# Feature-major inputs, states and outputs in place of turns on TensorE, in a two-layer streaming encoder

**Profile.** One profiled execution on the slowest core, in us unless ns is written; L12 is line 12 of the kernel. 1 busy time (PEld: TensorE's weight loads), 2 busy tenths in 40 slices (PEclk: granted clock), 3 DMA queues, 4 the chain that ended last, 5 costly groups with the idle time before them and its releaser, 6 DMA issues.

```text
span 3048.8 us, 58140 instructions; the slowest of 8 cores (3031.9 to 3048.8 us)
## 1 busy us (share of the span) xinstructions
PE 2838.3 (93%) x15590; PEld 1340.6 (44%) x15590; DVE 1920.7 (63%) x4137; ACT 1582.1 (52%) x3371; POOL 1456.0 (48%) x1649
## 2 busy tenths in 40 slices
PE   4789898889999999999999999999999999999997
PEld 2344434334444444444444444444444444444443
DVE  3487466486484766757575675757476575757572
ACT  1465264365463746545464755546374654536462
POOL 1365364265263645545363544536264553626362
PEclk7799999999999999999999999999999999999998
DMA  9398754797844535454554645454554645354353
GB/s 187 93 209 194 166 169 115 162 200 182 224 148 138 191 123 166 128 156 140 162 162 125 199 136 155 138 152 139 151 176 128 198 137 153 132 150 143 109 175 110
DMA packets 157023, 474.04 MB, mean 155 GB/s; under 512 B 17880, under 2 KB 20390, under 8 KB 156582
## 3 DMA queue, kind: packets, MB, share of 16 engines
q1 hardware_dynamic: 141990, 422.74, 43.5%
q0 software_dynamic: 14720, 47.59, 10.4%
HBM read 452.71 MB, written 65.12 MB: 170 GB/s over the span
## 4 chain that ended last, share of the span: by engine, by line
PE 65%; DVE 10%; issue 9%; DMA 6%; ACT 6%; POOL 4%; DVEq 0%; SPq 0%; ACTq 0%; POOLq 0%
PE psb L813 24%; PE psb L845 16%; PE psb L652 9%; PE psb L794 7%; PE psb L689 2%; POOL sq L1438 2%; DVE cc L1396 2%; POOL act L1438 1%; DMA im_d<-wsF 1%; ACT cc L860 1%; DVE cc L1392 1%; DMA y_p<-scr 1%; ACT Pn L860 1%; DVE ast L1327 1%; PE psb L638 1%
## 5 line engine op out<-in xcount | busy, mean ns | idle before, releaser
L813 PE MATMUL psb<-hnF,wsF 128*128 128x512 bf16 x5376 | 1216.2, 381 | 23.6 <-DVE fhalo L1402 10.2
L813 PEld LDWEIGHTS psb<-hnF,wsF 128*128 128x128 bf16 x5376 | 518.7, 98 | 655.8 <-issue 65.5
L860 ACT ACTIVATE cc<-psb,coltS 128x512 f32<-128x512 f32 x704 | 477.6, 689 | 568.0 <-PE psb L813 445.4
L845 PE MATMUL psb<-act,wsF 128*128 128x512 bf16 x2816 | 662.3, 383 | 13.4 <-DMA wsF<-wd 9.4
L1438 POOL TENSOR_TENSOR cc<-cc,ct 128x511 f32<-128x511 f32 x352 | 447.3, 1271 | 187.6 <-DVE fhalo L1402 117.5
L1438 POOL TENSOR_TENSOR act<-cc 128x512 bf16<-128x512 f32 x352 | 463.6, 1319 | 0.1
L845 PEld LDWEIGHTS psb<-act,wsF 128*128 128x128 bf16 x2816 | 265.5, 98 | 322.9 <-issue 34.8
L652 PE MATMUL psb<-hnM,wsM 128*128 128x512 bf16 x1608 | 378.3, 381 | 9.8 <-ACT stg L860 3.8
L1392 DVE SCALAR_TENSOR_TENSOR cc<-psb,coltS,cc 128x511 f32<-128x511 f32 x352 | 262.2, 745 | 189.1 <-ACT cc L860 189.0
L1396 DVE SCALAR_TENSOR_TENSOR cc<-psb,coltS,cc 128x510 f32<-128x510 f32 x352 | 261.1, 742 | 53.5 <-ACT ct L860 52.3
L1394 DVE SCALAR_TENSOR_TENSOR cc<-psb,coltS,cc 128x510 f32<-128x510 f32 x352 | 263.3, 748 | 37.7 <-DVE cc L1392 1.4
(11 more groups left out here) (231 smaller groups left out, 3222.9 us busy)
## 6 DMA issues: line engine op xcount, KB each, us to landing
wsF<-im_u SPq DMA_DIRECT2D x308, 512.0 KB, 4.1
wsM<-im_m SPq DMA_DIRECT2D x168, 512.0 KB, 4.1
wsF<-im_d SPq DMA_DIRECT2D x224, 352.0 KB, 3.1
wsF<-wu POOLq DMA_DIRECT2D x44, 512.0 KB, 8.5
im_u<-wsF SPq DMA_DIRECT2D x44, 512.0 KB, 7.5
y_p<-scr SPq DMA_DIRECT2D x64, 256.0 KB, 2.8
io<-x_p SPq DMA_DIRECT2D x56, 256.0 KB, 6.7
wsF<-wd POOLq DMA_DIRECT2D x32, 352.0 KB, 7.3
```

Source lines behind the costliest of these rows:

```text
L813: ins = e.matmul(b[:, p.sm * h * 256:p.sm * h * 256 + n], lhsT=wt[:, o:o + 128], rhs=p.hnF[:, k, 0:n], start=k == 0, stop=k == 7)
L845: ins = e.matmul(b[:, 0:n], lhsT=wt[:, k * 128:(k + 1) * 128], rhs=p.act[:, half * HK + k, 0:n], start=half == 0 and k == 0, stop=half == ...
L860: return self.e.activation(out=out, in_=in_, func=func, **kw)
```

**Old kernel.**

- measured time: 3052.35 us, median of 2 runs (3051.22 to 3053.47)
- profiled execution: 3050.3 us, span 3048.8 us (core 3, the slowest; the others 3031.9 to 3047.6)
- TensorE matmul busy, clock granted: 2838.3 us, 93%; 0.974 on average
- VectorE, ScalarE, GpSimd busy: 1920.7 us (63%), 1582.1 us (52%), 1456.0 us (48%)
- FFN up matmuls (L813), 128x512: 5376, 1216.2 us busy
- the three tap instructions of VectorE (L1392 to L1396): 742 to 748 ns each, 352 of each
- the two halo copies of VectorE (L1401, L1402): 150 ns each
- GpSimd add of two 128x512 fp32: 1267 to 1271 ns
- waited ahead of the turns of x (L591): 12.1 us for the sample's x, 7.0 us for x from `io`, 7.2 us for x in `cc` at the start
- column table landed, in the chain of waits: 24.6 us after the start
- DMA busy in the first fortieth of the span: 9 tenths, 187 GB/s

**Computes.**

```python
D_MODEL, BATCH, SEQ, DEPTH, DEC_BATCH, DEC_SEQ = 1024, 16, 2048, 2, 8, 32
def rmsnorm(x, g):
    y = x * lax.rsqrt(jnp.mean(x * x, axis=-1, keepdims=True) + 1e-6)
    return y * g
def trunk_layer(x, lp, pos0, past):
    z = rmsnorm(x, lp['g_mix']) @ lp['w_in']            # 1024 -> 2048, split in q k v | conv | gMLP | pool
    ...                                                # window attention, gated conv, gMLP, trailing pools
    x = x + jnp.concatenate([o_attn, o_conv, o_gmlp, o_pool], axis=-1) @ lp['w_out']
    up = rmsnorm(x, lp['g_ffn']) @ lp['w_up']           # 1024 -> 5632
    up, ffn_state = causal_dwconv(up, ffn_past, lp['ffn_conv_w'])   # 3 taps in time
    gate, val = jnp.split(up, 2, axis=-1)
    return x + (jax.nn.silu(gate) * val) @ lp['w_down'], states     # 2816 -> 1024
def reference(...):                                    # prompt (no past) and sample (with past)
    for l in range(DEPTH):
        x, st = trunk_layer(x, lp[l], pos0, past[l])
    return rmsnorm(x, g_final), states                  # the states of k, v, conv, pool and ffn are outputs too
```

**Change tried.** The host now gives x as blocks of 128 features x 8 groups x 512 tokens, and the states feature-major; y and the state outputs leave in the same way and are turned on the host. x is loaded by DMA straight into `xT`, group by group, as soon as the final norm has made its product of the same group of the unit that was there. All transposes of TensorE for input, states and outputs go, and so do ScalarE's copies from PSUM to `xT`. The final norm is done like the others: squares by ScalarE and partial sums by GpSimd, seven adds a unit, in the down slots of the stage that finishes the unit (the last at the next up slot 0), one 128x512 matmul with ones, Ln and Exp on ScalarE, eight products on VectorE in up slots 0 to 3 into a ring of four tiles, and eight stores. At the start a few waits between table loads are gone as well.

```diff
     def slot_up(self, s, j, mp, fp, op):
 
-        if op and 1 <= j < 5:
-            self.fin_y(op[0], j - 1)
-        if len(op) > 1 and j == 5:
-            self.fin_y(op[1], 0)
-        if op and j < 4:
-            self.fin_rs(op[0], j)
-        if len(op) > 1 and j == 4:
-            self.fin_rs(op[1], 0)
+        if j == 0:
+            for p in op:
+                self.fin_sq(p, 7)
         if fp:
             if len(fp) > 1 and j:
                 self.up(fp[1], j - 1)
             self.f_load(s, j + 3)
             self.up(fp[0], j)
             self.f_store(s, j)
-        if mp and mp[0].l == 0 and 1 <= j < 5:
-            self.load_turn(mp[0], j - 1)
+        if op and j == 0:
+            self.fin_sum(op[0])
+            self.fin_rs(op[0])
         if op and j < 4:
-            self.fin_turn(op[0], j)
-            self.fin_sq(op[0], j)
+            self.fin_y(op[0], 2 * j)
+            self.fin_y(op[0], 2 * j + 1)
+        if op and 1 <= j < 5:
+            for c in (2 * j - 2, 2 * j - 1):
+                self.fin_store(op[0], c)
+                if mp:
+                    self.x_load(mp[0], c)
         if len(op) > 1 and j == 4:
-            self.fin_turn(op[1], 0)
-            self.fin_sq(op[1], 0)
-        if mp and mp[0].l == 0 and 1 <= j < 5:
-            self.load(mp[0], j - 1)
-            if s:
-                self.io_load(s, j)
+            self.fin_sum(op[1])
+            self.fin_rs(op[1])
+            for c in range(8):
+                self.fin_y(op[1], c)
+        if len(op) > 1 and j == 5:
+            self.fin_store(op[1], 7)
         if not mp:
             return
         main, both = mp[0], len(mp) > 1
-        if s == 0 and j == 4:
-            self.load_turn(mp[1], 0)
-            self.load(mp[1], 0)
-        if s in (0, 2) and j == 5:
...
         if fp:
             for p in fp:
                 self.down(p, d)
-                if p.last and d == 2:
-                    self.state_out("f", p)
                 if p.last and d == 4:
                     self.state_save("f", p)
             self.f_store(s, NUT + d)
+        if fp and fp[0].l == 1 and d % 2 and d >= 3:
+            for p in fp:
+                self.fin_sq(p, (d - 3) // 2)
         if not mp:
             return
         main, both = mp[0], len(mp) > 1
+        if s == 0 and d == 8:
+            for c in range(8):
+                self.x_load(self.c.parts[1][0], c)
...
-    def load_turn(self, p, tb):
-        e, s = self.e, self.s
-        for half in range(2):
-            st = self.c.stage(p, tb, half)
-            e.wait_ge(*self.c.staged(p, tb, half))
-            b = self.bank("m", ("ld", p.u, p.x, tb, half), s.act_mix.at("ld", p.u, p.x, tb, half))
-            for c4 in range(4):
-                ins = e.transpose(out=b[:, c4 * 128:c4 * 128 + p.nt], in_=st[0:p.nt, c4 * 128:(c4 + 1) * 128], identity=self.m["ident"][0:p.nt, 0:p.nt])
-            ins.then_inc(*s.pe_mix.inc("ld", p.u, p.x, tb, half))
...
-    def state_turn(self, kind, p, src, rows):
-        b = self.bank("m", ("so", kind) + p.id, self.s.act_state.at(kind, *p.id))
-        self.e.transpose(out=b[0:rows, 0:128], in_=src, identity=self.m["ident"][:, :]).then_inc(*self.s.pe_state.inc(kind, *p.id))
...
-    def fin_turn(self, p, tb):
+    def fin_sum(self, p):
         e, s = self.e, self.s
-        for half in range(2):
-            e.wait_ge(*s.dve_x.at("dn", *p.id, half * 4 + 3))
-            b = self.bank("m", ("fin",) + p.id + (tb, half), s.dve_fin.at("y", *p.id, tb, half), s.act_fin.at("sq", *p.id, tb, half))
-            for c4 in range(4):
-                ins = e.transpose(out=b[0:p.nt, c4 * 128:(c4 + 1) * 128], in_=p.xT[:, half * 4 + c4, tb * 128:tb * 128 + p.nt], identity=self.m["ident"][:, :])
-            ins.then_inc(*s.pe_fin.inc(*p.id, tb, half))
+        b = self.bank("m", ("norm", "Y") + p.id, s.dve_fin.at("y", *p.id, 7))
+        e.wait_ge(*s.pool_fin.at("acc", *p.id, 7))
+        e.matmul(b[:, 0:p.n], lhsT=self.m["ones"][:, :], rhs=self.c.ring["sq"].buf("Y", *p.id, 0)[:, 0:p.n], start=True, stop=True).then_inc(*s.pe_norm.inc("Y", *p.id, 0))
...
-    def load(self, p, tb):
-        s = self.s
-        for half in range(2):
-            self.e.wait_ge(*s.pe_mix.at("ld", p.u, p.x, tb, half))
-            if not p.sm and p.u >= 2:
-                self.e.wait_ge(*s.pe_fin.at(p.i - 2, 0, tb, half))
-            i_ = self.ps("ld", p.u, p.x, tb, half)[:].rearrange("p (c t) -> p c t", c=4)[:, :, 0:p.nt]
-            self.act(p.xT[:, half * 4:half * 4 + 4, tb * 128:tb * 128 + p.nt], i_, AF.Copy).then_inc(*s.act_mix.inc("ld", p.u, p.x, tb, half))
...
-        if k == 0 and kind == "M" and self.c.fin_in(p.i):
-            e.wait_ge(*s.act_fin.at("sq", *self.c.fin_in(p.i), 1))
+        if k == 0 and kind == "M" and self.c.fin_in(p):
+            e.wait_ge(*s.pool_fin.at("acc", *self.c.fin_in(p), 7))
         for z in range(2):
             i, c = 2 * (k % 2) + z, 2 * k + z
             if kind == "F":
                 e.wait_ge(*s.dve_x.at("wo", *p.id, c))
             elif p.l == 1:
                 e.wait_ge(*s.dve_x.at("dn", p.i - 2, p.x, c))
-            elif k == 0 and z == 0:
-                e.wait_ge(*s.act_mix.at("ld", p.u, p.x, p.nb - 1, 0))
-            elif k == 2 and z == 0:
-                e.wait_ge(*s.act_mix.at("ld", p.u, p.x, p.nb - 1, 1))
+            else:
+                e.wait_ge(*self.c.x_landed(p, c))
...
-    def fin_sq(self, p, tb):
-        e, s, m, nt = self.e, self.s, self.m, p.nt
-        f = self.c.ring["fin"]
-        ss, r = f.buf(*p.id, tb)
-        if f.before(*p.id, tb):
-            e.wait_ge(*s.dve_fin.at("y", *f.before(*p.id, tb), 1))
-        e.wait_ge(*s.pe_mix.at("P1", min(p.i + 1, NST - 1), 0))
-        for half in range(2):
-            e.wait_ge(*s.pe_fin.at(*p.id, tb, half))
-            if self.c.y_before(p, tb):
-                e.wait_ge(*s.act_fin.at("sq", *self.c.y_before(p, tb), half))
-            b = self.ps("fin", *p.id, tb, half)
-            self.act(self.c.parts[0][0].hnM[0:nt, 6 + half, :], b[0:nt, 0:512], AF.Square, scale=D ** -0.5, accum_out=ss[0:nt, half:half + 1]).then_inc(*s.act_fin.inc("sq", *p.id, tb, half))
+    def fin_sq(self, p, c):
+        e, s = self.e, self.s
+        if c == 0:
+            e.wait_ge(*s.pe_mix.at("P1", *(p.id if p.sm else (min(p.i + 1, NST - 1), 0))))
+        if c >= 2:
+            e.wait_ge(*s.pool_fin.at("acc", *p.id, max(c - 2, 1)))
+        e.wait_ge(*s.dve_x.at("dn", *p.id, c))
+        self.act(self.c.fin_part(p, c % 2), p.xT[:, c, 0:p.n], AF.Square, scale=D ** -0.5).then_inc(*s.act_fin.inc("sq", *p.id, c))
+
+    def fin_rs(self, p):
+        e, s, n = self.e, self.s, p.n
+        b = self.ps("norm", "Y", *p.id)
+        e.wait_ge(*s.pe_norm.at("Y", *p.id, 0))
+        self.act(b[:, 0:n], b[:, 0:n], AF.Ln, bias=self.m["colt"][:, C_EPS:C_EPS + 1], scale=1.0).then_inc(*s.act_fin.inc("ln", *p.id))
+        e.wait_ge(*s.act_fin.at("ln", *p.id))
+        self.act(b[:, 0:n], b[:, 0:n], AF.Exp, scale=-0.5).then_inc(*s.act_fin.inc("rs", *p.id))
...
-    def fin_y(self, p, tb):
-        e, s, m, nt = self.e, self.s, self.m, p.nt
-        ss, r = self.c.ring["fin"].buf(*p.id, tb)
-        e.wait_ge(*s.pool_fin.at("r", *p.id, tb))
-        for half in range(2):
-            before = self.c.y_before(p, tb)
-            if before:
-                e.wait_ge(*s.st_y[half].at(*before, half))
-            e.scalar_tensor_tensor(out=m["SC"][3 + half][0:nt, 0:512], in0=self.ps("fin", *p.id, tb, half)[0:nt, 0:512], scalar=r[0:nt, 0:1],
-                                   in1=m["bct"][0:nt, 1024 + half * 512:1536 + half * 512], op0=ALU.mult, op1=ALU.mult).then_inc(*s.dve_fin.inc("y", *p.id, tb, half))
+    def fin_y(self, p, c):
+        e, s, m, n = self.e, self.s, self.m, p.n
+        if c == 0:
+            e.wait_ge(*s.act_fin.at("rs", *p.id))
+        if p.sm:
+            out = m["ys"][:, c, :]
+        else:
+            ring = self.c.ring["yb"]
+            if ring.before(*p.id, c):
+                e.wait_ge(*s.st_y[ring.slot(*p.id, c)].at(*ring.before(*p.id, c)))
+            out = ring.buf(*p.id, c)[:, 0:n]
+        e.scalar_tensor_tensor(out=out, in0=p.xT[:, c, 0:n], scalar=m["colt"][:, C_GFIN + c:C_GFIN + c + 1], in1=self.ps("norm", "Y", *p.id)[:, 0:n], op0=ALU.mult, op1=ALU.mult).then_inc(*s.dve_fin.inc("y", *p.id, c))
 
 
 class GpSimd(Engine):
-    def fin_rs(self, p, tb):
-        e, s, nt = self.e, self.s, p.nt
-        ss, r = self.c.ring["fin"].buf(*p.id, tb)
-        if self.c.ring["fin"].before(*p.id, tb):
-            e.wait_ge(*s.dve_fin.at("y", *self.c.ring["fin"].before(*p.id, tb), 1))
-        e.wait_ge(*s.act_fin.at("sq", *p.id, tb, 1))
+    def fin_sq(self, p, c):
+
+        if c == 0:
+            return
+        e, s, n = self.e, self.s, p.n
+        ring = self.c.ring["sq"]
+        acc = self.c.fin_part(p, 2)
+        e.wait_ge(*s.act_fin.at("sq", *p.id, c))
+        if c > 1:
+            e.wait_ge(*s.pool_fin.at("acc", *p.id, c - 1))
```

(134 more changed lines are left out.)

259 lines of the change are left out of this document (74 added, 185 removed).

**Predicted.** The prediction took TensorE, busy 93% of the span, as the bound: 85 us saved in the steady part, 8 at the start and 3 in the tail, less 21 given back, make 75 us, so 2978 us, range 2956 to 3006.

**Effect.** The kernel after takes 3014.41 us, median of 11 runs, where the kernel before takes 3053.3 us in the same sessions. The profiled execution took 3000.3 us. First its page: the span with TensorE's busy time, ScalarE's and GpSimd's, three lines of the costliest groups, and two of the DMA issues (KB each, median us to landing).

What follows compares the result with a forecast made beforehand.

Steps and rivals of the forecast that it cites:

- the 85 us taken off TensorE: Steady part: input turns 31.3 us, final turns 38.3, waits 6.5 and about 7, state turns some 5, less about 3 for sums.
- 3 us a stage given back: VectorE's four slots with eight products, 4.0 us against TensorE's 3.6, plus its stand for the rsqrt; seven stages, 21 us.
- the new sum: Final norm on TensorE: the eight new sums were forecast to cost about 3 us in all.
- the start: Before the first projection, at 43.5 us: x lands in place, but column table and mixer weights still hold it; 8 us gained.
- 31.3 and 38.3 us: TensorE time forecast as removed: 31.3 us of input turns after the first tile and 38.3 us of final turns.
- 13.5 us of waits before the turns: TensorE waits counted as removed: 6.5 us ahead of the final turns, about 7 us ahead of the input turns for x.
- its worst case: Final stages: VectorE's stand blocks up banks and weight loads, 15 us a stage, cast weights hold the start; 3069 us.
- the tail: From first final turn to last output product, 15 us before; the new norm's tail was forecast some 3 us shorter.

**Why the prediction was wrong.**

The forecast was 2978 us, 2956 to 3006, with 0.75 on faster by over 2%. Measured were 3014.41 us in the median and a ratio of 0.9855, so 44 us or 1.5% faster: the direction held, the size was 1.7 times too large, and the likeliest class was missed.

**The main cause.** The step that failed is the 85 us taken off TensorE, all of them counted as won but for 3 us a stage given back: the forecast took TensorE for the only bound of the slots with turns. In the six stages in which one unit gets its final norm while the next is loaded, that time was partly smaller than priced and partly refilled by waits. Worked out from the traces, one such stage, mean of eight cores (us):

```
                                                      length   TensorE busy   idle
kernel before                                          180.0          174.6    5.5
kernel before, 3 of 4 turns left out                   179.3          170.6    8.7
kernel after                                           176.1          167.6    8.5
kernel after, 7/8 of x's bytes left out                174.2          167.2    7.0
kernel after, 7 us of matmuls put back                 178.5          173.5    5.0
```

TensorE got 7.0 us of work less, and 3.1 us of it came back as idle time: of that 1.9 us are GpSimd's sums, most of it the last partial sum of the new norm, 1.5 us weights that landed late, 0.7 us VectorE's halo copies, against 1.3 us of old waits for x and for the old product that went. That TensorE did not bound these stages alone is measured in both directions: with 3 of 4 turns left out of the kernel before and nothing else, the kernel took 0.9981 of its time, 6 us less, and such a stage shrank by 0.7 us; with 7 us of TensorE time put back into the kernel after, such a stage grew by 2.4 us, the kernel by 10 to 13 us.

**Where the missing time lies.** The forecast had about 46 of its 75 us in those six stages: 11.1 us of turns and waits, less 0.4 us for the new sum and 3 us given back, 7.7 us each. They gave 23.5 us, 3.9 each. Of the 3.8 us missing in each, half is work that was priced too high (8.9 us forecast, 7.0 us gone) and half is idle time (1.2 us more forecast, 3.1 us more measured). All other places together were forecast at 29 us and gave 30 us in the mean of the cores: 6.7 us at the start (8 forecast), 14.5 us in stages 1 to 3, 9.4 us in the last FFN and tail. That agreement may be luck in part, as no run takes the 14.5 us apart. So the cores' mean is short of the forecast by 21 us, and the timed slowest core by 31 us.

**The turns were priced too high.** The forecast took the busy time of their groups, 31.3 and 38.3 us for 488 turns, 0.143 us each. A group's busy time has the pipeline's tail in it, which overlaps the next group. From the first of eight turns to the next matmul it is 0.87 us (2384.69 to 2385.56 in the timeline of the kernel before), 0.109 us each, an estimate of 53 us in all. The balance above agrees: 64 turns less and one sum more took 7.0 us off TensorE's busy time in a stage. One turn of a block lasts 272 to 273 ns in the trace. The Trainium skill, "TensorE: Matmul & The Clock Gate", Part 4: PE-mode transpose, gives about 275 ns for a 128x128 bf16 transpose in one kernel's context. The trace agrees on the duration, here for fp32, while what a turn costs the queue is two fifths of it.

**Idle time ahead of the turns was taken as gain.** 13.5 us of waits before the turns were added to the sum. A wait says that something else set the pace, and with the instruction that waited gone another can wait in its place. In the kernel before with 3 of 4 turns left out it grew: TensorE waited 23.7 us for VectorE's product of the final norm, 4.1 us before. In the kernel after these waits are gone, 1.3 us a stage, and the new ones are larger.

**The give-back was foreseen in kind, not in size or place.** Three us a stage were charged for VectorE's four crowded slots. (An up slot is sixteen 128x512 matmuls of TensorE, 3.5 us; an ordinary stage is one without a final norm.) Up to slot 5 that is about right in size: the stage after is 2.9 us behind an ordinary one there. But 2.0 us of it are the wait for the new sum, which was not charged by itself. Between slots 5 and 8, behind the products, another 3.0 us are lost, 14.1 us in place of the 11.1 us of an ordinary stage. There x (2.1 MB a unit), y (as much) and the weights share the DMA engines. Slots 1 to 5, in which x and y are issued, now pass in 14.8 us and not in 22.5. An estimate from these rows: sixteen transfers of 256 KB and five of 512 KB are 6.8 MB, which would take 460 GB/s in 14.8 us and 300 GB/s in 22.5, and the 4 us windows shown from these stages moved at most 410 GB/s. So they land late: a store of y took 7.2 us to land and not 2.8. With seven eighths of x's bytes left out it took 3.3 us, slots 5 to 8 took 12.1 us, TensorE's wait for weights there was gone (1.3 us with all of x), the stage took 174.2 us and the kernel 2986.57 us, 11 us less. The forecast named transfers only at the start and in its worst case.

**Right were** the start, 6.7 us in the mean of the cores where 8 were forecast (first projection at 36.6 us and not 43.5), and the tail. From the last FFN matmul to the end of VectorE's last product it is 12.2 us in place of 15.2, and 3 us less were forecast. To the end of the span it is 15 us in place of 21, since the last stores also land sooner, 2.9 us after that product and not 6.2. The old norm's loop (turn, square, rsqrt, product, next turn) undone in the kernel before, on top of 3 of 4 turns and 3 of 4 parts of ScalarE's copies and squares left out, shortened the last FFN and tail by another 6.5 us, so the loop held that part.

**Left open.** The 14.5 us of stages 1 to 3 are not taken apart; with 3 of 4 turns left out of the kernel before they fell by 3 us only. The stretches in which the granted clock was 0.50 fell there from 51 to 37 us in the mean of the cores, which at half the speed is worth up to 7 us. That the timed runs gained 44 us where the cores' mean in the profiles gained 54 has two parts. In the eight timed runs of the kernel after that give the ratio, the cores' mean was 2990.9 us, 4 us above the profiled one; and the slowest core lay 15.1 us above the mean (9 to 25 us), where it is 8.4 us in the profile before. Why the cores spread more is not shown. That transfers are the floor in the kernel before as well rests on one run, the one with the loop undone: VectorE waited 4.9 us a stage for the stores of y, and such a stage was still 7.3 us longer than an ordinary one. No run leaves out those stores or the loads of x in the kernel before.

**What to carry to other kernels.**

A queue that is 97% busy in a stretch, as TensorE's was here (174.6 of 180.0 us), is not shown to be its bound: other chains of nearly the same length may run beside it. Before pricing a removal at an engine's busy time, lay the same work's other queues and its DMA share over the same slots, and take the spacing of starts as the cost of an instruction, not its duration or its group's busy time. And when a stretch gets shorter, its transfers are pressed together with it; ask whether loads that the next stretch needs were hidden in the time that is to go.

**What the runs showed of the hardware.**

Transfers slow one another well before the average says so: the packets of the kernel after took 55% of the engines' time over the whole span, and yet in the final stages windows of 4 us stand at 0.93 to 1.09, where a 512 KB weight tile took 12 us to land against 4.3 us in the median. Windows at such a share moved 221 to 410 GB/s, so the share alone does not tell the rate; the two highest moved 403 and 410 GB/s. The Trainium skill, "DMA: Bandwidth & Descriptors", Specifications, names about 358 GB/s as the share of the memory that a core gets and 435 GB/s as the ceiling of the fabric; these two short windows lie between the two figures.

A wait of TensorE can cost twice. In the kernel after, 2.5 us without weights were followed by sixteen matmuls at a granted clock of 0.50 that took 6.44 us in place of 3.6 us. In the kernel before with 3 of 4 turns, 3 of 4 parts of ScalarE's copies and squares and the old norm's loop left out, the same followed waits for a block of x and for a store: a window with a clock of 0.57. Of the 48 final stages of the kernel after (six on each of eight cores) 14 had a stretch at the lower level. The ordinary stages, whose longest wait of TensorE was 1.2 us, had none on any of the eight cores, before or after.
